# Halves of the rotary embedding swapped by DMAs instead of matmuls, with a finer start and an earlier index stage, in a hybrid attention step on eight cores

### Which function is being tuned?

```python
def partial_rope(x, cos, sin):                   # half = 8
    x1, x2 = x[..., :half], x[..., half:ROT_DIM]
    return concatenate([x1 * cos - x2 * sin, x2 * cos + x1 * sin, x[..., ROT_DIM:]], -1)

fq, fk, fv, ff, dq, dk, dv, iq, ik, iw = split(x @ w_in)   # 8 heads x 64 each for f*, dq; dk, dv 2 x 64; iq 4 x 64; ik 64; iw 4
logf = log_sigmoid(ff + b_forget)
dq, dk, iq, ik = partial_rope(each of them)
# forgetting attention, 8 heads: causal, the logits take the cumulative sum of logf
fox = softmax(fq fk^T / 8 + ct_q - ct_k + causal) fv
# sparse attention, 8 query heads, 2 key heads: the 256 best admissible keys by an index score
score = sum_h iw_h * relu(iq_h ik^T)
idx = top_k(score + admissible, 256)
dsa = softmax over idx of (dq dk^T / 8), times dv
h = layer_norm(ALPHA * x + concat(fox, dsa) @ w_out)
y = layer_norm(ALPHA * h + (silu(h @ w_gate) * (h @ w_up)) @ w_down)
# the same for the sample rows, whose keys are the caches and their own; the outputs are y and the new keys, values and logf
```

### What was edited?

The first three chunks of x are split in thirds (the first two also loaded so), and the weights of the first two units come in three pieces. The four rotary turns by matmul are gone: small DMAs copy the rows of each half to the other half's place in a zeroed tile, the sign being put into the sine table. The index queries, and then the logits, come right behind the first stage, ahead of most of "fk0". The swap of the sparse queries is issued at the end of the loads on SyncE, ahead of the late weights.

```diff
-UNITS = ["ik", "dk", "fk0", "iq0", "iq1", "fk1", "fk2", "fk3", ...
+UNITS = ["ik", "dk", "iq0", "iq1", "fk0", "fk1", "fk2", "fk3", ...
-PIECES = [slice(0, 2), slice(2, KD)]
+PIECES = [slice(0, 2), slice(2, 4), slice(4, KD)]
+IN_THIRDS = 3
+INDEX_AT = 5
...
+        def swap_halves(eng, to, source, signal):
+            for head in range(0, P, HD):
+                for row in (0, HALF):
+                    eng.dma_start(to[head + row:head + row + HALF, :], source[head + HALF - row:head + 2 * HALF - row, :]).then_inc(signal, 16)
... SyncE, start
-            for c in range(3):
-                rows = slice(c * TC, (c + 1) * TC)
-                sp.dma_start(x_raw[0][:, rows], x_chunks[0][:, rows]).then_inc(x_first_loaded[c], 16)
-            load_piece(1, 0)
-            load_x(1)
-            load_piece(0, 1)
-            load_piece(1, 1)
-            for k in range(2, 5):
+            for k in range(2):
+                for c, rows in enumerate(thirds_of(k)):
+                    sp.dma_start(x_raw[k][:, rows], x_chunks[k][:, rows]).then_inc(x_first_loaded[3 * k + c], 16)
+                if k == 0:
+                    load_piece(1, 0)
+            for part in range(1, len(PIECES)):
+                for i in range(2):
+                    load_piece(i, part)
+                load_x(2 * part)
+                load_x(2 * part + 1)
...
+            sp.wait_ge(unit_out, U["ik"] + 1)
+            for head in range(0, P, HD):
+                sp.dma_start(ik_twice[head:head + HD, :], ikff[0:HD, :]).then_inc(ik_turned, 16)
+            sp.wait_ge(unit_out, U["dk"] + 1)
+            sp.wait_ge(turn_zeroed, 3)
+            swap_halves(sp, dk_turn, dkT, dk_turned)
+            sp.wait_ge(unit_out, U["iq1"] + 1)
+            swap_halves(sp, *(tile.rearrange("p a n -> p (a n)") for tile in (iq_turn, iq_raw)), iq_turned)
+            load(5)
             load(6)
...
                     sp.dma_start(mask_s[cut * SAMPLE_ROWS:(cut + 1) * SAMPLE_ROWS, cols], of_row).then_inc(mask_s_loaded, 16)
 
+            sp.wait_ge(unit_out, len(UNITS))
+            sp.wait_ge(turn_zeroed, 4)
+            swap_halves(sp, *(tile.rearrange("p a n -> p (a n)") for tile in (dq_turn, dq_raw)), dq_turned)
+
             for j in range(UNITS_2):
                 load_2(j)
... ScalarE
+            for head in range(0, P, HD):
+                for row in (0, HALF):
+                    act.dma_start(ik_turn[head + row:head + row + HALF, :], ikff[HALF - row:2 * HALF - row, :]).then_inc(ik_turned, 16)
             keys_out("dk", dkT)
...
             queries_out("dq3")
             turned_out(2)
-            turned_queries_out()
             turned_out(3)
... VectorE
+            for c, rows in enumerate(thirds_of(k)):
+                dve.wait_ge(x_hi_done, x_parts(k) + 1 + c)
+                nc.vector.tensor_tensor(x_lo[:, k, rows], x_raw[k % XR][:, rows], f32(x_hi[:, k, rows]), ALU.subtract).then_inc(x_lo_done, 1)
...
+            dve.wait_ge(ik_turned, 96)
+            did(nc.vector.tensor_tensor(ikT[:, :], ik_twice[:, :], key_cos[:, :], ALU.mult))
+            did(nc.vector.tensor_tensor(ik_turn[:, :], ik_turn[:, :], key_sin[:, :], ALU.mult))
... GpSimd
-            pool.wait_ge(dq_out, 2)
+            pool.wait_ge(dq_turned, 64)
... TensorE
-            keys("fk0", [0, 1, 2])
-            turn_ik(0)
-            keys("fk0", [3])
-            turn_ik(1)
-            keys("fk0", [4])
-            turn_ik(2)
-            keys("fk0", [5, 6, 7])
             queries("iq0")
             queries("iq1")
...
-            nc.tensor.matmul(pp[:, 6, 0:2 * OWN], rot, iq_raw[:, :, :].rearrange("p a n -> p (a n)"), start=True, stop=True).then_inc(iq_turned, 1)
...
             for n in range(INDEX_STEPS):
                 index_logits(n)
-                keys(*(("fk1", [n + 3]) if n + 3 < KD else ("fk2", [0])))
-            turn_dk(0)
-            turn_dk(1)
-            keys("fk2", [1, 2])
-            turn_dk(2)
+                keys(*(("fk0", [n + INDEX_AT]) if n + INDEX_AT < KD else ("fk1", [n + INDEX_AT - KD])))
...
             turn(2)
-            rotate_queries()
             turn(3)
```

More of the change, by code:

```diff
@@ L55 @@
 CUT = PAST // CUTS
-UNITS = ["ik", "dk", "fk0", "iq0", "iq1", "fk1", "fk2", "fk3", "fv0", "fv1", "fv2", "fv3", "dv",
+UNITS = ["ik", "dk", "iq0", "iq1", "fk0", "fk1", "fk2", "fk3", "fv0", "fv1", "fv2", "fv3", "dv",
          "fq0", "fq1", "fq2", "fq3", "dq0", "dq1", "dq2", "dq3"]
@@ L70 @@
 UNSCALED = 3
-PIECES = [slice(0, 2), slice(2, KD)]
-X_STEPS = KD + 2
+PIECES = [slice(0, 2), slice(2, 4), slice(4, KD)]
+IN_THIRDS = 3
+INDEX_AT = 5
+X_STEPS = KD + 2 * IN_THIRDS
 XR = 7
@@ L89 @@
 FOX_S, DSA_S = ITEMS.index(("fox_s", 0)), ITEMS.index(("dsa_s", 0))
-USERS = {4: [("unit", "dq0"), ("rotary", 0), ("logits", FOX_S), ("turn", FOX_S), ("logits", DSA_S), ("group", 4), ("group", 5), ("pick", FOX_S), ("pick", DSA_S), ("group", 8)],
-         7: [("unit", "dq3"), ("rotary", 0), ("group", 0), ("group", 1), ("group", 2), ("group", 3), ("group", 6), ("group", 7)]}
+USERS = {4: [("unit", "dq0"), ("logits", FOX_S), ("turn", FOX_S), ("logits", DSA_S), ("group", 4), ("group", 5), ("pick", FOX_S), ("pick", DSA_S), ("group", 8)],
+         7: [("unit", "dq3"), ("group", 0), ("group", 1), ("group", 2), ("group", 3), ("group", 6), ("group", 7)]}
 C_IDENT, C_ROT, C_DUP, C_DUPROT, C_COS, C_SIN = 0, P, 2 * P, 3 * P, 4 * P, 4 * P + OWN
@@ L136, in build @@
         eps = at("eps", [P, 1], F32)
+        sign = at("sign_of_turned", [P, 1], F32)
+        spare_sign = at("spare_of_sign", [P, P], F32)
         early_root = at("early_root", [P, 1], F32)
@@ L191, in build @@
         dq_turn = again("dq_turn", [P, PAIRS, OWN], F32)
-        dk_turn = Places(nc, mask_at, mask_at + 4 * ROWS)("dk_turn", [P, ROWS], F32)
+        dk_turn = Places(nc, kT_at + 4 * 2 * ROWS, kT_at + 4 * 3 * ROWS)("dk_turn", [P, ROWS], F32)
+        ik_twice = Places(nc, kT_at + 4 * 3 * ROWS, kT_at + 4 * 4 * ROWS)("ik_twice", [P, ROWS], F32)
+        ik_turn = Places(nc, relu_s_at, mask_at)("ik_turn", [P, ROWS], F32)
         w_raw_at = at.at
@@ L284, in build @@
         w_loaded = [sem(f"w_loaded{s}") for s in range(RING_2)]
-        early_loaded = [sem(f"early_loaded{s}") for s in range(4)]
+        early_loaded = [sem(f"early_loaded{s}") for s in range(2 * len(PIECES))]
         early_hi, early_lo, query_loaded = sem("early_hi"), sem("early_lo"), [sem(f"query_loaded{s}") for s in range(2)]
-        x_first_loaded = [sem(f"x_first_loaded{c}") for c in range(3)]
+        x_first_loaded = [sem(f"x_first_loaded{c}") for c in range(6)]
         x_loaded = [sem(f"x_loaded{s}") for s in range(XR)]
@@ L301, in build @@
         dk_turned, v_turned, dq_turned, iw_done = sem("dk_turned"), sem("v_turned"), sem("dq_turned"), sem("iw_done")
+        turn_zeroed, signed = sem("turn_zeroed"), sem("signed")
         iw_flipped, iw_rows_out, ik_copied = sem("iw_flipped"), sem("iw_rows_out"), sem("ik_copied")
@@ L307, in build @@
         x_hi_done, hi_done, unit_out, iw_out, iw_spread_out = sem("x_hi_done"), sem("hi_done"), sem("unit_out"), sem("iw_out"), sem("iw_spread_out")
-        gate_act, log_done, relu_done, dk_out = sem("gate_act"), sem("log_done"), sem("relu_done"), sem("dk_out")
-        v_out, dq_out, exp_done, eT_first, inv_out = sem("v_out"), sem("dq_out"), sem("exp_done"), sem("eT_first"), sem("inv_out")
+        gate_act, log_done, relu_done = sem("gate_act"), sem("log_done"), sem("relu_done")
+        v_out, exp_done, eT_first, inv_out = sem("v_out"), sem("exp_done"), sem("eT_first"), sem("inv_out")
         squared, h_done, silu_done = sem("squared"), sem("h_done"), sem("silu_done")
@@ L331, in loads, with x_parts, thirds_of @@
             return 16 * (1 + sum(1 for j in range(2, i) if slot(j) == slot(i)))
+        def x_parts(k):
+            return k + 2 * min(k, IN_THIRDS)
+        def thirds_of(k):
+            return [slice(c * TC, (c + 1) * TC) for c in range(3)] if k < IN_THIRDS else [slice(0, ROWS)]
         def wait_lo(eng, s):
-            eng.wait_ge(*((early_lo, 3 + s) if s < 2 else (lo_first, 1) if s == 2 else (lo_done, s - 2)))
+            eng.wait_ge(*((early_lo, 2 * len(PIECES) - 1 + s) if s < 2 else (lo_first, 1) if s == 2 else (lo_done, s - 2)))
         def wait_slot(eng, i):
@@ L422, in wait_bank @@
                 eng.wait_ge(unit_out, U[n] + 1)
-            elif kind == "rotary":
-                eng.wait_ge(dq_out, 2)
             elif kind == "group":
@@ L447, in load_x @@
                 if k >= XR:
-                    sp.wait_ge(x_lo_done, k - XR + 3)
+                    sp.wait_ge(x_lo_done, x_parts(k - XR + 1))
                 sp.dma_start(x_raw[k % XR][:, :], x_chunks[k]).then_inc(x_loaded[k % XR], 16)
@@ L461, in _ @@
             load_piece(0, 0)
-            for c in range(3):
-                rows = slice(c * TC, (c + 1) * TC)
-                sp.dma_start(x_raw[0][:, rows], x_chunks[0][:, rows]).then_inc(x_first_loaded[c], 16)
-            load_piece(1, 0)
-            load_x(1)
```

(147 more changed lines are left out.)

### Where does the old version spend its time?

The page is one execution under the profiler, slowest core; times in us unless marked ns, Lnnn a source line. Parts: engine busy times, 40 slices in busy tenths (PEclk is TensorE's granted clock), DMA queues, the critical chain, the costliest instruction groups (busy, mean ns, idle before and its releaser), DMA issues.

```text
span 391.4 us, 7372 instructions; the slowest of 8 cores (386.7 to 391.4 us)
## 1 busy us (share of the span) xinstructions
PE 375.4 (96%) x2991; PEld 346.1 (88%) x2991; DVE 186.2 (48%) x621; ACT 112.9 (29%) x210; POOL 51.4 (13%) x58
## 2 busy tenths in 40 slices
PE   6799999999999999999999979999999999999993
PEld 5699797689999999997768759999999999999992
DVE  1560311279999999995666762345100000001116
ACT  3542021464511341144665642114100000200003
POOL 0000020249713222000260300000000000000000
PEclk9899999999999999999999998999999999999998
DMA  7999024400563335039910771699999988881001
GB/s 167 331 277 267 26 44 151 123 3 1 180 262 111 109 115 176 0 118 305 335 33 2 267 269 61 213 319 330 332 339 328 342 323 275 274 270 44 2 2 56
DMA packets 20842, 70.24 MB, mean 179 GB/s; under 512 B 3392, under 2 KB 4672, under 8 KB 20552
## 3 DMA queue, kind: packets, MB, share of 16 engines
q1 hardware_dynamic: 20776, 69.70, 54.9%
q10 hardware_dynamic: 32, 0.07, 0.1%
HBM read 63.39 MB, written 6.37 MB: 178 GB/s over the span
## 4 chain that ended last, share of the span: by engine, by line
PE 92%; DVE 3%; DMA 2%; issue 1%; SPq 1%; ACT 0%; DVEq 0%
PE pp L1321 34%; PE pp L993 11%; PE pp L995 11%; PE pp L994 11%; PE pp L1012 5%; PE pp L1212 4%; PE pp L1245 4%; DMA x_raw<-in_xT 2%; PE pp L1156 2%; PE pp L1145 2%; PE pp L1070 1%; PE pp L1039 1%; PE pp L1337 1%; DVE probs L1612 1%; PE pp L1023 1%
## 5 line engine op out<-in xcount | busy, mean ns | idle before, releaser
L993 PE MATMUL pp<-x_hi,w_hi 128*128 128x352 f32 (+1 forms) x264 | 88.7, 336 | 4.6 <-DVE x_lo L1434 2.5
L995 PE MATMUL pp<-x_hi,w_lo 128*128 128x352 f32 (+1 forms) x264 | 85.5, 324 | 0.0
L994 PE MATMUL pp<-x_lo,w_hi 128*128 128x352 f32 (+1 forms) x264 | 85.5, 324 | 0.0
L993 PEld LDWEIGHTS pp<-x_hi,w_hi 128*128 128x128 f32 (+1 forms) x264 | 48.9, 185 | 12.6 <-issue 6.8
L1321 PE MATMUL pp<-hT,w 128*128 128x132 f32 x512 | 58.1, 276 | 0.0
L1321 PEld LDWEIGHTS pp<-hT,w 128*128 128x128 f32 x512 | 57.8, 190 | 0.0
L994 PEld LDWEIGHTS pp<-x_lo,w_hi 128*128 128x128 f32 (+1 forms) x264 | 49.1, 186 | 0.6
L995 PEld LDWEIGHTS pp<-x_hi,w_lo 128*128 128x128 f32 (+1 forms) x264 | 48.9, 185 | 0.5
L1511 DVE TENSOR_SCALAR_CACHE_REDUCE rank<-score,cand 128x1024 f32<-128x1024 f32 x33 | 42.0, 1274 | 0.0
L1321 PE MATMUL pp<-acts,w 128*128 128x132 f32 x308 | 35.0, 276 | 0.0
L1832 DVE TENSOR_TENSOR acts<-silu,pp 128x132 f32<-128x132 f32 x19 | 5.6, 293 | 61.6 <-PE pp L1321 61.6
(11 more groups left out here) (257 smaller groups left out, 514.9 us busy)
## 6 DMA issues: line engine op xcount, KB each, us to landing
w<-in_w_late SPq DMA_DIRECT2D x43, 512.0 KB, 10.6
w_raw<-in_w_in SPq DMA_DIRECT2D x17, 512.0 KB, 5.3
w<-in_w_down SPq DMA_DIRECT2D x14, 512.0 KB, 4.7
w_raw<-in_w_late SPq DMA_DIRECT2D x9, 512.0 KB, 8.4
x_raw<-in_xT SPq DMA_DIRECT2D x7, 528.0 KB, 11.3
w<-in_w_down SPq DMA_DIRECT2D x7, 384.0 KB, 5.1
out_fkT<-fox_kT SPq DMA_DIRECT2D x4, 528.0 KB, 9.8
out_fvT<-vT SPq DMA_DIRECT2D x4, 528.0 KB, 2.9
```

Source lines behind the costliest of these rows:

```text
L993: nc.tensor.matmul(out, hi[:, k, 0:cols], x_hi[:, k, rows], start=k == 0, stop=False)
L994: nc.tensor.matmul(out, hi[:, k, 0:cols], x_lo[:, k, rows], start=False, stop=False)
L995: mm = nc.tensor.matmul(out, lo[:, k, 0:cols], x_hi[:, k, rows], start=False, stop=k == KD - 1)
```

### What were the times without the change?

| | |
|---|---|
| median of 3 runs | 391.85 us (391.69 to 392.27) |
| profiled execution: its time, and the span of its slowest core | 393.22 us, 391.4 us |
| TensorE (PE) busy | 375.4 us, 96% |
| VectorE, ScalarE, GpSimd busy | 186.2, 112.9, 51.4 us |
| chain that ended last, by engine | PE 92%, DVE 3%, DMA 2% |
| 12.4 to 20 us: PE busy, its granted clock | 5.05 us, 0.78 |
| 20 to 37 us: the same | 17.00 us, 1.00 |
| 165 to 250 us: the same | 81.81 us, 0.98 |

### Did it help?

Run time went up by 4.5%.

The changed kernel takes 409.8 us (408.62 to 410.54, 4 runs) against 392.06 us before: ratio 1.045, 95% interval 1.0435 to 1.0464. It is slower by 17.7 us, and outside the range that was forecast (388.0 to 397.5 us). In the comparisons further down some executions of both kernels were slow ones, with one die at a lower clock; the medians and ratios given there are those of the others, which were four executions of the edited kernel in each comparison, except two for the matmuls put back, three for both edits at once and nine for the finer start.

The account below looks back on a forecast made before the run. The prediction took TensorE, 96% busy, to bound the kernel. It summed 391.85 - 9.8 (path ahead of attention) + 10.6 (sparse queries' wait) + 1.7 (half clock) = 394.3, and said 393.5 us as small waits may be shorter, range 388.0 to 397.5.

Parts of the forecast that it names:

- The sparse queries: Ahead of the sample's turn: their swap, issued behind the sample mask's broadcast, makes TensorE stand about 10.6 us.
- the half clock: Behind the wait for the sparse queries: TensorE comes back at half clock, costing 1.7 us more, as at the start.
- The index stage: Logits come some 10 us behind the index queries' projections, more than the small swaps need; no wait expected.
- The finer start: Start of the kernel: TensorE's wait for x's second chunk and the half clock go; 2.7 us of 4.2 kept.
- The removed turns: Ahead of attention: turns taken off TensorE save up to 4.6 us (index key), 0.6 (index queries), 1.8 (sparse keys).

Follow-up runs that it names:

- both edits at once: The changed kernel with GpSimd's rotation of the sparse keys held back until the index queries are rotated, and the sparse queries turned by matmuls again: 387.4 us, ratio 0.988.

### Why was the prediction wrong?

The direction was right and the size was not: 393.5 us was forecast, 409.8 us came. The main cause of the measured loss is two new waits of TensorE, of which only one was foreseen: one for the sparse queries, whose halves are swapped by DMA (13.1 us), and one for the index queries, whose rotation on VectorE was held up by GpSimd's work beside it (8.9 us). Undoing both took the changed kernel from 409.8 to 387.4 us.

**The sparse queries: the mechanism was right.** The forecast was that the swap, issued by SyncE behind the broadcast of the sample mask, would hold ScalarE's cast and with it the sample's exponential, which stands behind the cast in ScalarE's order; it put the wait at 10.6 us and the half clock at 1.7 us. TensorE waited 8.5 to 10.7 us, and turn and weighing right behind took 1.94 and 3.68 us instead of 1.09 and 1.97. With the turn put back on TensorE alone the kernel took 396.7 us, so this part costs 13.1 us (12.3 forecast). The parts came out a little differently: the four issues took 2.66 us where the forecast had some 1.6, the landing 1.5 us where it had 2, and the half clock cost 2.6 us on those two groups alone, not 1.7. With the swap only issued ahead of the broadcast it took 403.4 us: 6.4 us are the place in SyncE's order.

**The index stage: the step that failed.** The forecast said that the logits come some 10 us behind the projections of the index queries, more than the small swaps need, and so without a wait. The 10 us were right (the projections ended at 39.1 us, the logits were due at 49.8), but TensorE stood 8.0 to 11.2 us there. Two things were left out. First, the time of the swaps: ScalarE took 4.67 us for four issues, and VectorE could use the index key's rows 8.6 us after the first of them began (36.8 to 45.3 us), not after the 2 us or so that the forecast gave a landing elsewhere. That alone cost little: with the swaps as late and only GpSimd out of the way, TensorE stood 3.4 us at most. Secondly, GpSimd's rotation of the sparse keys came to lie beside VectorE's rotation of the index key and queries. In the kernel before GpSimd rotated them from 86.1 to 93.6 us, and VectorE had the index queries rotated by 62.8 us; the change moved GpSimd's to 47.1 us, as it put it ahead of the weights' splits in GpSimd's order and its swap ahead of the index queries' in SyncE's. Four of VectorE's instructions took 11.1 us there instead of 2.6 us (1.26 and three times 0.43). With nothing but GpSimd held back until the index queries were rotated they took 1.26 and 0.43 us again, and the kernel took 400.9 us: 8.9 us of the loss. The Trainium skill, "SBUF — State Buffer", section "Who interferes with whom", states the rule: "A DVE instruction with two SBUF inputs contends with a GpSimd instruction that reads SBUF", and calls the ports that the two share an exclusive lock. The trace agrees: three of the four held-up instructions end 0.3 us behind an instruction of GpSimd, the fourth 1.1 us, and GpSimd's own were held too, at 2.98 and 3.42 us where they took 2.41 and 2.42 us with VectorE out of the way. The change also moved one operand of one of the four, the product with the sine table, from PSUM to SBUF. The other three had both inputs in SBUF before the change as well, and were quick there with no GpSimd instruction beside them, so the overlap in time is what made them slow.

**The finer start: a term mis-sized.** The forecast kept 2.7 us of the 4.2 us that the wait for the second chunk of x and the half clock behind it cost. Those 4.2 us were read in the slowest core alone. It was late among the eight: its last matmul for the index key's unit began at 35.2 us, that of the other seven at 32.1 to 32.8 us. Over the eight cores the median moved from 32.5 to 32.0 us in the changed kernel. With the finer start alone it came at 31.2 us, and that kernel measured 391.5 us, ratio 0.9988 (0.9972 to 1.0005), no difference that can be told.

**The removed turns: the gain was partly spent.** The forecast's sum holds 7.1 us for the turns of the index key, the index queries and the sparse keys (its terms of up to 4.6, 0.6 and 1.8 us make 7.0). With both waits undone TensorE was busy for 368.6 us against 375.4 us in the slowest cores, so 6.8 us less, and yet the whole of the rest is worth only 4.7 us. In that kernel TensorE still stood 2.4 us for the index queries and 1.9 us for ScalarE's copy of the index weights, which comes behind ScalarE's issues of the swaps. That these two waits are what is missing is likely, but was not tried.

In sum, from the kernel before: + 13.1 us for the swap of the sparse queries, + 8.9 us for VectorE held by GpSimd, - 4.7 us for all the rest gives + 17.3 us, where + 17.7 us was measured. The forecast had + 12.3, nothing and - 9.8 us. So of the 16.3 us between 393.5 and 409.8 us, 8.9 are the wait that was put at nothing and 5.1 the gain that was put too high. What the late swaps alone leave of that wait is in the 4.7 us.

### What carries over to other kernels?

A small DMA in place of a short matmul pays only if the whole chain (wait to issue, issue, landing, the engine that reads it) fits ahead of the next user: here 1.1 us of matmuls became a chain that held TensorE for 8.5 us and more. Look at what already stands in the issuing queue and in the order of the engine that waits, since ScalarE held an unrelated exponential behind the cast. And when operations of VectorE and GpSimd on SBUF move in time, look at what they come to lie beside: here a single wait, put ahead of GpSimd's rotation of the sparse keys, took 8.9 us off the changed kernel.

### What did the runs show of the hardware?

- A TENSOR_TENSOR of VectorE with both inputs in SBUF (128x264) took 2.45 to 2.63 us instead of 0.43 us beside GpSimd's, and ended about 0.3 us behind GpSimd's instruction each of the three times; with GpSimd elsewhere it took 0.43 us again. GpSimd's (128x1056) took 2.98 and 3.42 us there and 2.41 and 2.42 us alone.
- VectorE's counting instruction in the kernel before, with one tile in SBUF as its input (128x1024), took 1.24 to 1.28 us in all of its 33 executions, those beside GpSimd's rotation (86.1 to 93.6 us) included.
- Four issues of swaps of 8 rows by 1056 columns took 4.67 us on ScalarE's queue and 2.78 us on SyncE's, so 1.17 and 0.70 us each. The DMA engines were busier during the first (a share of 1.01, against 0.42 when SyncE's began); why the issues differ wasn't tried.
- The same small swap was read 1.5 us behind its last issue with almost nothing else under way and 5.8 us behind it while the past keys and values were still being loaded. The Trainium skill, "DMA: Bandwidth & Descriptors", section "Queues, rings and completion order", says that descriptors are consumed in ring order on each DMA engine; the 5.8 us agree with that.
- After TensorE had stood 8.5 us the next 32 weighing matmuls took 3.68 us at the lower of its two clocks (1.2 GHz of 2.4), where they took 1.97 us at the higher one.
